# Differential attention: RMSNorm sums and scale by matmul instead of reduce and transpose

## The diff under test

The product with the values swaps its operands, so that `y` comes out with the value columns on the partitions and the queries along the free axis, as it is stored. The sum of squares of a query now runs across partitions. Eight matmuls of one output column, with a tile of squares as weights and a column of 1/128 as moving data, give the mean squares with queries on the partitions; they stand between the third and the fourth of the products ahead. VectorE adds eps, takes the reciprocal of the root, and writes eight diagonal matrices with 128 times that factor. Two matmuls of 512 columns with the matrix of 1/128 as weights spread the factors over all partitions, and `finish` multiplies `y` by gain and factor and then, in an operation of its own, by the gate.

```diff
+        self.mean_mat = sb("mean_mat", [P, P])
...
+        nc.vector.memset(m.mean_mat[:, :], 1.0 / P)
...
                     act.wait_ge(var_done, CREDIT + c * 1 + 1)
-                    nc.scalar.activation(roots, variances, ACT.Sqrt, scale=1.0 / P).then_inc(root_done, 1)
+                    nc.scalar.activation(roots, variances, ACT.Sqrt).then_inc(root_done, 1)
...
-                        nc.vector.tensor_scalar(eps_col(t), stat(t, 2), stat(t, 2), EPS * P, ALU.mult, ALU.mult).then_inc(coef, 1)
+                        nc.vector.tensor_scalar(eps_col(t), stat(t, 2), stat(t, 2), EPS, ALU.mult, ALU.mult).then_inc(coef, 1)
...
                     def root_mean_square():
 
-                        for half in range(2):
-                            v.wait_ge(sq_done, CREDIT + c * 2 + (half + 1))
-                            nc.vector.reduce_sum(variances[:, 4 * half:4 * half + 4],
-                                                 sq[:, half * 512:half * 512 + 512].rearrange("p (t n) -> p t n", n=P), AX)\
-                                .then_inc(summed, 1)
-                        v.wait_ge(summed, CREDIT + c * 2 + 2)
-                        nc.vector.tensor_tensor(variances, variances, m.stats[:, 32:32 + NQ], ALU.add).then_inc(var_done, 1)
+                        v.wait_ge(ms_done, CREDIT + c * NQ + NQ)
+                        nc.vector.tensor_tensor(variances, m.bank(6, NQ), m.stats[:, 32:32 + NQ], ALU.add).then_inc(var_done, 1)
                         v.wait_ge(root_done, CREDIT + c * 1 + 1)
                         nc.vector.reciprocal(inv_rms, roots).then_inc(inv_done, 1)
                         v.wait_ge(inv_done, CREDIT + c * 1 + 1)
-                        for half in range(2):
-                            inv = inv_rms[:, 4 * half:4 * half + 4]
-                            nc.vector.tensor_tensor(by_query(half), by_query(half),
-                                                    bass.AP(inv.tensor, inv.offset, [list(inv.ap[0]), [1, 4], [0, P]]), ALU.mult)\
-                                .then_inc(y_normed, 1)
+                        for t in range(NQ):
+                            nc.vector.tensor_scalar(sq[:, t * P:(t + 1) * P], m.ident[:, :], inv_rms[:, t:t + 1], float(P),
+                                                    ALU.mult, ALU.mult).then_inc(diag_ready, 1)
 
                     def finish(half):
 
                         cols = slice(half * 512, half * 512 + 512)
                         v.wait_ge(spread, CREDIT + c * 2 + (half + 1))
-                        nc.vector.scalar_tensor_tensor(m.y[:, cols], m.bank(6 + half), m.sub_gain[:, :], m.gate[:, cols],
-                                                       ALU.mult, ALU.mult).then_inc(y_ready, 1)
+                        nc.vector.scalar_tensor_tensor(y_sb[:, cols], y_sb[:, cols], m.sub_gain[:, :], m.bank(6 + half),
+                                                       ALU.mult, ALU.mult).then_inc(fin, 1)
+                        v.wait_ge(fin, CREDIT + c * 2 + (half + 1))
+                        nc.vector.tensor_tensor(m.y[:, cols], y_sb[:, cols], m.gate[:, cols], ALU.mult).then_inc(y_ready, 1)
...
                         for i in range(cnt):
-                            mm = nc.tensor.matmul(m.psum[:, 7, (t % 4) * P:(t % 4 + 1) * P], far.pt[:, n % 4, i * P:(i + 1) * P],
-                                                  far.v[:, a + i, :], start=(a + i == 0), stop=(a + i == KEYS - 1))
+                            mm = nc.tensor.matmul(m.psum[:, 7, (t % 4) * P:(t % 4 + 1) * P], far.v[:, a + i, :],
+                                                  far.pt[:, n % 4, i * P:(i + 1) * P], start=(a + i == 0), stop=(a + i == KEYS - 1))
...
                     ahead(2)
+                    pe.wait_ge(sq_done, CREDIT + c * 2 + 2)
+                    for t in range(NQ):
+                        nc.tensor.matmul(m.psum[:, 6, t:t + 1], sq[:, t * P:(t + 1) * P], m.mean_mat[:, 0:1],
+                                         start=True, stop=True).then_inc(ms_done, 1)
                     ahead(3)
                     for half in range(2):
-                        pe.wait_ge(y_normed, CREDIT + c * 2 + (half + 1))
-                        for t in range(4):
-                            mm = nc.tensor.transpose(m.psum[:, 6 + half, t * P:(t + 1) * P],
-                                                     y_sb[:, (4 * half + t) * P:(4 * half + t + 1) * P], m.ident[:, :])
-                        mm.then_inc(spread, 1)
+                        pe.wait_ge(diag_ready, CREDIT + c * NQ + 4 * (half + 1))
+                        nc.tensor.matmul(m.bank(6 + half), m.mean_mat[:, :], sq[:, half * 512:half * 512 + 512],
+                                         start=True, stop=True).then_inc(spread, 1)
```

More of the change, by code:

```diff
@@ L1450, in differential @@
     turned, pt_ready, av_done = sem("turned"), sem("pt_ready"), sem("av_done")
-    y_raw, sq_done, summed, var_done = sem("y_raw"), sem("sq_done"), sem("summed"), sem("var_done")
-    root_done, inv_done, y_normed, spread = sem("root_done"), sem("inv_done"), sem("y_normed"), sem("spread")
-    y_ready, y_stored = sem("y_ready"), sem("y_stored")
+    y_raw, sq_done, ms_done, var_done = sem("y_raw"), sem("sq_done"), sem("ms_done"), sem("var_done")
+    root_done, inv_done, diag_ready, spread = sem("root_done"), sem("inv_done"), sem("diag_ready"), sem("spread")
+    y_ready, y_stored, fin = sem("y_ready"), sem("y_stored"), sem("fin")
     NQ = LAT_TILES
@@ L1662, in combine @@
                         nc.vector.scalar_tensor_tensor(e0, e1, stat(t, 5), e0, ALU.mult, ALU.add).then_inc(p_ready, 1)
-                    def by_query(half):
-                        return y_sb[:, half * 512:half * 512 + 512].rearrange("p (t n) -> p t n", n=P)
                     def root_mean_square():
-                        for half in range(2):
-                            v.wait_ge(sq_done, CREDIT + c * 2 + (half + 1))
-                            nc.vector.reduce_sum(variances[:, 4 * half:4 * half + 4],
-                                                 sq[:, half * 512:half * 512 + 512].rearrange("p (t n) -> p t n", n=P), AX)\
-                                .then_inc(summed, 1)
-                        v.wait_ge(summed, CREDIT + c * 2 + 2)
-                        nc.vector.tensor_tensor(variances, variances, m.stats[:, 32:32 + NQ], ALU.add).then_inc(var_done, 1)
+                        v.wait_ge(ms_done, CREDIT + c * NQ + NQ)
+                        nc.vector.tensor_tensor(variances, m.bank(6, NQ), m.stats[:, 32:32 + NQ], ALU.add).then_inc(var_done, 1)
                         v.wait_ge(root_done, CREDIT + c * 1 + 1)
```

## The computation

```python
def _rms_norm(x, g):
    ms = jnp.mean(jnp.square(x), axis=-1, keepdims=True)
    return (x * lax.rsqrt(ms + LN_EPS)) * g

def _diff_core(q, k, v, lam, scale):
    s = jnp.einsum('bhmqd,bhmkd->bhmqk', q, k) * scale
    p = jax.nn.softmax(s, axis=-1)
    a = p[:, :, 0] - lam * p[:, :, 1]
    return jnp.einsum('bhqk,bhkv->bhqv', a, v)

# in the mixer, for each head (128 values wide)
y = _rms_norm(_diff_core(q, k_all, v_all, lam, scale), subln_g) * (1.0 - lambda_init)
out = (y * jax.nn.silu(z)) @ w_out[l]
```

## Where the time went without the edit

| | before |
|---|---|
| time, median of 3 runs | 1819.72 us (1819.65 to 1820.48) |
| the profiled execution's own time | 1819.72 us |
| its span | 1817.9 us |
| granted TensorE clock, mean | 0.998 of full speed |
| TensorE matmul busy | 1781.4 us (98%) |
| TensorE weight load busy | 1541.5 us (85%) |
| VectorE busy | 1260.0 us (69%) |
| ScalarE busy | 925.2 us (51%) |
| GpSimd busy | 268.3 us (15%) |

### One profiled run, no edit

The page is one execution under the profiler, slowest core; times in us unless marked ns, Lnnn a source line. Parts: engine busy times, 40 slices in busy tenths (PEclk is TensorE's granted clock), DMA queues, the critical chain, the costliest instruction groups (busy, mean ns, idle before and its releaser), DMA issues. The chain is left out here.

```text
span 1817.9 us, 30832 instructions
## 1 busy us (share of the span) xinstructions
PE 1781.4 (98%) x10525; PEld 1541.5 (85%) x10525; DVE 1260.0 (69%) x2268; ACT 925.2 (51%) x1680; POOL 268.3 (15%) x219
## 2 busy tenths in 40 slices
PE   7999999999999999989999999999999999999998
PEld 4898989888888888878878988888888888898886
DVE  6677776867677767774877576584848485756758
ACT  2555555565555656570045556464737465554500
POOL 3200000000000000165441010100001010102951
PEclk9999999999999999999999999999999999999999
DMA  9312121212222221234511010101010000101343
GB/s 347 87 52 86 45 85 40 79 54 75 61 75 61 58 78 49 88 96 162 189 70 36 13 46 4 42 12 46 12 35 23 35 23 14 44 12 45 101 154 119
DMA packets 73663, 124.92 MB, mean 69 GB/s; under 512 B 41312, under 2 KB 41472, under 8 KB 73488
## 3 DMA queue, kind: packets, MB, share of 16 engines
q1 hardware_dynamic: 68496, 106.48, 18.3%
q0 software_dynamic: 2384, 8.39, 1.7%
q10 hardware_dynamic: 2736, 9.44, 1.3%
HBM read 106.54 MB, written 17.73 MB: 68 GB/s over the span
## 5 line engine op out<-in xcount | busy, mean ns | idle before, releaser
L522 PE MATMUL acc<-h_hi,w_hi 128*128 128x512 f32 (+1 forms) x1408 | 524.5, 373 | 2.3 <-DVE w_lo L505 1.1
L522 PE MATMUL acc<-h_hi,w_lo 128*128 128x512 f32 (+1 forms) x1408 | 508.7, 361 | 0.0
L522 PE MATMUL acc<-h_lo,w_hi 128*128 128x512 f32 (+1 forms) x1408 | 508.1, 361 | 0.0
L522 PEld LDWEIGHTS acc<-h_hi,w_lo 128*128 128x128 f32 x1408 | 265.5, 189 | 41.5
L522 PEld LDWEIGHTS acc<-h_hi,w_hi 128*128 128x128 f32 x1408 | 265.9, 189 | 39.1 <-DVE h_lo L447 3.6
L522 PEld LDWEIGHTS acc<-h_lo,w_hi 128*128 128x128 f32 x1408 | 266.4, 189 | 33.6
L1649 DVE TENSOR_REDUCE stats<-acc 128x1 f32<-128x1280 f32 x128 | 189.6, 1487 | 43.5 <-PE acc L1756 42.8
L1559 ACT ACTIVATE far_prob<-acc,stats 128x1280 f32<-128x1280 f32 x128 | 170.1, 1329 | 28.3 <-DVE stats L1649 26.6
L1566 ACT ACTIVATE far_pt<-acc 128x512 f32<-128x512 f32 (+1 forms) x192 | 101.0, 526 | 162.6 <-PE acc L1765 159.2
L1756 PE MATMUL acc<-k_dup,q_stack 128*128 128x512 f32 (+1 forms) x768 | 176.9, 367 | 1.8 <-ACT far_prob L1559 0.4
L1160 ACT ACTIVATE near_pt_hi<-acc 128x384 fp32r<-128x384 f32 (+1 forms) x208 | 110.4, 531 | 122.6 <-PE acc L1347 104.4
(11 more groups left out here) (207 smaller groups left out, 2961.7 us busy)
## 6 DMA issues: line engine op xcount, KB each, us to landing
w_raw<-in_w_in SPq DMA_DIRECT2D x64, 512.0 KB, 3.3
near_late_slots<-in_w_mod SPq DMA_DIRECT2D x64, 256.0 KB, 2.6
w_raw<-in_w_out SPq DMA_DIRECT2D x16, 512.0 KB, 3.3
w_raw<-y_t POOLq DMA_DIRECT2D x14, 448.0 KB, 5.2
y_t<-y SPq DMA_DIRECT2D x7, 640.0 KB, 3.1
modulation_rows<-in_w_scale SPq DMA_DIRECT2D x8, 512.0 KB, 6.4
modulation_rows<-in_w_mod SPq DMA_DIRECT2D x8, 512.0 KB, 6.4
out_rows<-in_x SPq DMA_DIRECT2D x8, 512.0 KB, 4.7
```

The costliest lines, as they stand in the source:

```text
L522: mm = nc.tensor.matmul(m.bank(self.bank_of(j, c), w), wt[:, b % 2, k, :], ht[:, k, t0:t0 + w], start=(k == 0 and i == 0), stop=(k == KT - ...
```

## A guess before measuring

The prediction took TensorE, busy 98% of the span, to set the pace. Per chunk 1.8 + 0.2 + 1.8 - 1.0 = +2.8 us, +22 us in all, gave 1842 us, range 1836 to 1850.

## Timing with the edit

Change in run time: +1.2%.

| | before | after |
|---|---|---|
| time, median of four runs | 1819.68 us (1819.5 to 1820.48) | 1840.8 us (1840.79 to 1842.08) |
| ratio | | 1.0119, 95% interval 1.0106 to 1.0133 |
| span of the profiled execution | 1817.9 us | 1840.5 us |
| TensorE matmul busy | 1781.4 us | 1804.3 us |
| VectorE busy | 1260.0 us | 1264.2 us |

The change is slower by 21.1 us (forecast 22, at 1842 us), 2.64 us for each of the eight chunks. TensorE's busy time rose by 22.9 us, as much as the span (22.6 us); the granted clock is the same. The span grew by 1.5 us more than the median time, because the profiled execution of the changed kernel was a longer one: 1840.5 us, where the execution with the median time spanned 1839.0 us.

What follows compares the result with a forecast made beforehand.

Steps and rivals of the forecast that it cites:

- A plain fp32 matmul counted as two passes: TensorE's plain fp32 matmuls: each is two passes, since the code has 640 and the trace 1280 records with own weight loads.
- One-column matmuls priced by their weight loads: Eight added mean-square matmuls: 16 passes each still loading 128 weight columns, 16 x 0.111 = 1.8 us a chunk.
- the rival that they would not: One-column matmuls: weight loads don't overlap, 0.19 us each, giving a time near 1852 us; no separate chance given.
- The break into the run of products: One-column matmuls interrupting a run of products on TensorE: about 0.2 us a chunk more, an estimate.
- Spreading against transposes: Per chunk on TensorE: two spreading matmuls add 1.7 us plus 0.1 us; eight removed transposes save 0.99 us.
- The swapped operands: Values step on TensorE: both operands are plain fp32 and 128 by 128, so its cost should stay.
- the way to "not slower": Swapped values step saves 18 ns on each of 160 passes a chunk, giving 1819 us; same 0.03, faster 0.02.
- VectorE's longer tail: VectorE's finish, about 1 us later against TensorE, falls into its 2.0 us wait for ScalarE next chunk; counted as nothing.

## Looking back

### Why the prediction was right, and where a term was off

The main cause: TensorE sets the pace of the chunk, and the change gives it 2.6 us more to do in each of eight chunks. With the one-column matmuls taken out the changed kernel went from 1840.8 to 1826.79 us; with eight transposes in place of the two spreading matmuls alone to 1834.23 us; with both to 1820.03 us, where the kernel before had 1820.15 us. Nothing else in the change costs or gives anything that shows; the interval of that last run leaves room for 2 us either way.

- **A plain fp32 matmul counted as two passes.** This step decided the size. The prediction read it from the trace: the kernel before had 640 such matmuls with the values and 1280 records of them; the new ones appear twice as well, 128 records for 64 and 32 for 16. At one pass each, the same sum would have come to about 1.1 us a chunk (0.9 + 0.2 + 0.9 + 0.1 - 1.0) in place of 2.8, so 8 to 9 us in all. By the starts, the four passes of the two 512-column matmuls took 1.71 us, 0.43 us a pass and 0.86 us a matmul, where the fp32r products of the projections, of the same width, start 0.23 us apart: a factor of 3.7. The Trainium skill, "FP8 and Floating Point Precision", section TensorE Precision Notes, counts four passes through the array for true FP32. The trace comes near that in time, with the factor of 3.7, and shows each such matmul as two records.
- **One-column matmuls priced by their weight loads.** The prediction took 0.111 us for a pass from matmuls in which both the moving data and the weights are 128 columns. The trace of the changed kernel has the sixteen loads 0.112 us apart, with one moving column. Each load's own record lasts 0.192 us, so they overlap, and the rival that they would not (near 1852 us) did not occur. With 32 weight columns they stood 0.031 us apart, and 7.2 us of the 21 went: the load is what paces them. The Trainium skill, "TensorE: Matmul & The Clock Gate", section LDWEIGHTS (loading the stationary operand), gives a load in ns as about its columns divided by 1.2. By that an estimate is 107 ns for 128 columns and 27 ns for 32. Both distances lie 4 to 5 ns above it, while the loads' own records last longer, 192 and 112 ns.
- **The break into the run of products.** This term was too large: 1.8 us were taken for the sixteen passes and 0.2 us more for their interrupting the run of the next chunk's first products, 2.0 us together; 1.78 us were read from the starts, and taking them out won 1.75 us a chunk. The sixteen passes at 0.112 us are 1.79 us by themselves. The interruption shows as 0.08 us at the second matmul of the next product, and the stretch before that is as much shorter than sixteen passes (1.70 us): the first load starts together with the last matmul of the product before.
- **Spreading against transposes.** +0.8 us a chunk was forecast, 0.84 us read from the starts, and 0.82 us won by putting transposes back. That the difference came out so close is in part luck, as both of its terms were too large. The spreading matmuls were counted with 1.8 us and took 1.71. The transposes were counted with 1.0 us, from weight load to weight load, and took 0.87 from matmul to matmul: their first load started 0.23 us ahead of its matmul, that of the next group only 0.11 us. With the 0.22 us of the break, the three errors (-0.22 - 0.09 + 0.13) make the 2.8 us a chunk of the forecast the 2.62 us that were read.
- **The swapped operands.** No difference was forecast. Busy time (172.6 us) and mean (275 ns) are the same to the digit, and the weight loads of eight passes span 0.97 us in both traces (0.98 us in some groups of the changed kernel). So the way to "not slower" that the prediction named, 18 ns less on each pass, did not occur.
- **VectorE's longer tail.** It was counted as nothing, because the eight diagonals would be done while TensorE works on the fourth of those products, and because VectorE's finish, about 1 us later, would fall into a wait of 2.0 us for ScalarE. The diagonals ended at 1251.94 us in the chunk shown, 2.8 us before TensorE's first load for the spreading at 1254.76 us. In the last chunk, where fewer products cover them, the margin was 0.11 us (1756.89 against 1757.00 us). Counted from TensorE's start on the next group, VectorE finished 2.20 us later (1258.90 less 1256.70), where it was 1.17 us before (1248.83 less 1247.66): 1.03 us more. The wait for ScalarE shrank by as much, from 2.00 to 0.99 us. With TensorE's own additions undone and the tail left, the time was that of the kernel before, ratio 1.0001 (0.9991 to 1.0010).

### What to carry to other kernels

Where TensorE is busy all the time, a reduction moved onto it is paid in full: 2.6 us a chunk here. Nor was VectorE relieved by it, as the diagonals and the separate multiply took the place of the reductions and scalings: its busy time went from 1260.0 to 1264.2 us. Price a matmul by its passes, and each pass by the larger of two things, the loading of its weights and the passing of its moving columns. Here one output column cost as much as 128, since each pass needed its own 128 columns of weights (0.112 against 0.111 us), and 512 moving columns cost 0.43 us a pass. Count the records of a matmul in the trace against the code before taking a price from them.

### What the runs showed of the hardware

The distance between weight loads followed their columns down to 32 (0.112 us for 128, 0.031 us for 32), with only one moving column behind each. A transpose of 128 by 128 plain fp32 stands in the trace once and a matmul of the same shape twice, with both kinds of record 0.11 us apart, so a transpose costs half of the matmul: eight transposes took 0.87 us, eight matmuls of one output column 1.78 us.
